# Order of the mixing, of the tiles at the seam and of the last projection's first slices in a two-block kernel

### What is the reference?

```python
h = _rmsnorm(x, pre_g)
proj = h @ w_in           # z_ssm, xbc, dt_raw, q, k, v, f_raw, z_att, g_ssm, g_att
xbc = silu(causal_dwconv(xbc, conv_w, conv_b))   # four taps -> xs, b, c
# state-space branch, chunks of 128 tokens, 4 groups of 4 heads
decay = exp(where(causal, da_cs[l] - da_cs[s], -inf))
y_diag = (c @ b.T * decay) @ (xs * dt)           # "mixing": cb times decay
y_off = (c * exp(da_cs)) @ state_before          # "mixing": c times its decay
y_ssm = rms_norm_by_group((y_diag + y_off + xs * d_skip) * silu(z_ssm))
# attention branch, 16 heads, blocks of 128 queries
o = softmax(q @ k.T * scale + fcum_q - fcum_k, causal) @ v
y_att = o * silu(z_att)
merged = sigmoid(g_ssm) * (y_ssm @ w_branch_ssm) + sigmoid(g_att) * (y_att @ w_branch_att)
x = x + rms_norm(merged @ w_out) * post_g
```

### What does the change do?

Three edits to the plan. The eight mixing multiplications of a group are put directly behind the step with the decays' differences, and the seven units of weaving that stood between them come behind the mixing, in one stretch of ten. The fourth tile of `xbc` of group 0 becomes a plain, column-scaled tile, the fifth with `dtf`; the wait for the normalised activations goes to the first `z2` tile. The first two tiles of `wba` put their first six slices into the last attention units.

```diff
-    out = [("s_rows", g), ("s_silu", g), 3, ("s_ends", g), 5, ("s_turn", g), ("s_decays", g), 7]
-    out += [("s_mix", g, h) for h in range(HPG)] + [3, ("s_kv", g), 12, ("s_y", g), 2, ...
+    out = [("s_rows", g), ("s_silu", g), 3, ("s_ends", g), 5, ("s_turn", g), ("s_decays", g)]
+    out += [("s_mix", g, h) for h in range(HPG)] + [10, ("s_kv", g), 12, ("s_y", g), 2, ...

-        plain = [tile("dtf", n=64, bank=4)] + [t._replace(bank=b) for t, b in zip(x0, (0, 1, 7))]
+        plain = [tile("dtf", n=64, bank=4)] + [t._replace(bank=b) for t, b in zip(x0, (0, 1, 7, 5))]
...
-        rest = [x0[3]] + z2(0) + gs(0)
-        self.weave([24, ("dt_turn",), 16], self.dense([t._replace(bank=b) for t, b in zip(rest, (5, 6, 0, 1, 7))]))
+        rest = z2(0) + gs(0)
+        self.weave([16, ("dt_turn",), 16], self.dense([t._replace(bank=b) for t, b in zip(rest, (6, 0, 1, 7))]))

+        tail = [tile("wba", mt, mov="b", bank=mt % 2) for mt in range(KD)]
...
+            if u == ATT_UNITS - 1:
+                two = [self.dense([t]) for t in tail[:2]]
+                q = two[0][:6]
+            elif u == ATT_UNITS:
+                q = two[1][:6]
...
-        tail = [tile("wba", mt, mov="b") for mt in range(KD)]
-        q = self.dense([t._replace(bank=n % 2) for n, t in enumerate(tail)])
-        q[KD - 1].append(("post_rows",))
+        rest = self.dense(tail[2:])
+        two[0][KD - 1].append(("post_rows",))
         for k, (mt, _) in enumerate(OUT_HOMES):
-            q[(mt + 1) * KD - 1].append(("out_split", k))
-        self.run(q)
+            rest[(mt - 1) * KD - 1].append(("out_split", k))
+        self.run(two[0][6:] + two[1][6:] + rest)

-        return t.kind == "dtf" or (t.kind == "xbc" and t.i == 0 and t.j < 3)
+        return t.kind == "dtf" or (t.kind == "xbc" and t.i == 0)

-            elif t.kind == "xbc" and t.i == 0 and t.j == 3:
+            elif t.kind == "z2" and t.i == 0 and t.j == 0:
                 pe.wait_ge("a_ready", nth["rest", "np", k])
```

More of the change, by code:

```diff
@@ L142, in ssm_steps @@
 def ssm_steps(g):
-    out = [("s_rows", g), ("s_silu", g), 3, ("s_ends", g), 5, ("s_turn", g), ("s_decays", g), 7]
-    out += [("s_mix", g, h) for h in range(HPG)] + [3, ("s_kv", g), 12, ("s_y", g), 2, ("s_gate", g, 0), ("s_gate", g, 1), 8]
+    out = [("s_rows", g), ("s_silu", g), 3, ("s_ends", g), 5, ("s_turn", g), ("s_decays", g)]
+    out += [("s_mix", g, h) for h in range(HPG)] + [10, ("s_kv", g), 12, ("s_y", g), 2, ("s_gate", g, 0), ("s_gate", g, 1), 8]
     return out + [("s_sum", g), 5, ("s_spread", g), 2]
@@ L394, in build @@
         fill = [t._replace(bank=(n + 1) % 2) for n, t in enumerate(fill)]
+        assert len(fill) < ATT_UNITS
+        tail = [tile("wba", mt, mov="b", bank=mt % 2) for mt in range(KD)]
         self.add(("t_rows", 0), ("t_mask", 0), ("gates_back",))
```

### Where does the old version spend its time?

How to read it: one execution, slowest core, us unless ns; L and a number is a source line. 1 busy time by engine, 2 the same in 40 slices (tenths; PEclk the granted TensorE clock), 3 DMA queues, 4 the chain that set the end, 5 groups by cost and what they waited for, 6 DMA issues and landing times.

```text
span 1450.2 us, 17883 instructions
## 1 busy us (share of the span) xinstructions
PE 1382.7 (95%) x7291; PEld 1120.1 (77%) x7291; DVE 723.5 (50%) x1345; ACT 578.9 (40%) x886; POOL 66.9 (5%) x88
## 2 busy tenths in 40 slices
PE   5999998998999999999998999999999999999998
PEld 4787786786778888888886878778787777777787
DVE  2757444734453333333436684765554555555552
ACT  3642325232332232222324546365424556556431
POOL 3004001400000000000001000000000000000000
PEclk9999999999999999999999999999999999999999
DMA  9343234222523333333332423333234333233401
GB/s 357 82 131 102 88 102 131 88 88 61 200 73 88 101 101 88 101 95 93 93 98 80 118 71 119 94 110 102 59 102 131 88 88 88 77 84 88 174 28 46
DMA packets 215948, 148.99 MB, mean 103 GB/s; under 512 B 8101, under 2 KB 202898, under 8 KB 215354
## 3 DMA queue, kind: packets, MB, share of 16 engines
q1 hardware_dynamic: 210544, 133.48, 31.3%
q10 hardware_dynamic: 5322, 14.36, 2.7%
HBM read 144.07 MB, written 3.75 MB: 102 GB/s over the span
## 4 chain that ended last, share of the span: by engine, by line
PE 80%; DVE 10%; ACT 5%; issue 2%; DMA 2%; ACTq 1%; POOL 0%; DVEq 0%
PE bank L848 21%; PE bank L850 20%; PE bank L849 20%; DVE w_lo L1693 2%; PE bank L1141 2%; PE bank L1161 2%; PE bank L886 1%; PE bank L1000 1%; ACT w_hi L1252 1%; DMA s_csB<-row_scratch 1%; PE bank L1150 1%; PE bank L1013 1%; PE bank L1187 1%; PE bank L1185 1%; PE bank L1186 1%
## 5 line engine op out<-in xcount | busy, mean ns | idle before, releaser
L1693 DVE TENSOR_TENSOR w_lo<-raw,w_hi 128x1024 fp32r<-128x1024 f32 (+2 forms) x194 | 236.1, 1221 | 367.0 <-ACT w_hi L1252 366.0
L848 PE MATMUL bank<-a_hi,w_hi 128*128 128x512 f32 (+2 forms) x744 | 301.3, 405 | 5.5 <-DVE a_lo L1683 3.1
L850 PE MATMUL bank<-a_hi,w_lo 128*128 128x512 f32 (+2 forms) x744 | 293.4, 394 | 0.0
L849 PE MATMUL bank<-a_lo,w_hi 128*128 128x512 f32 (+2 forms) x744 | 293.2, 394 | 0.0
L848 PE MATMUL bank<-b_hi,w_hi 128*128 128x512 f32 x616 | 248.9, 404 | 10.0 <-DVE b_lo L1679 4.9
L850 PE MATMUL bank<-b_hi,w_lo 128*128 128x512 f32 x616 | 242.3, 393 | 0.0
L849 PE MATMUL bank<-b_lo,w_hi 128*128 128x512 f32 x616 | 241.8, 392 | 0.0
L1252 ACT ACTIVATE w_hi<-raw 128x1024 fp32r<-128x1024 f32 (+2 forms) x194 | 200.2, 1035 | 83.0 <-PE bank L850 73.1
L848 PEld LDWEIGHTS bank<-a_hi,w_hi 128*128 128x128 f32 (+2 forms) x744 | 140.9, 189 | 40.5 <-issue 11.3
L850 PEld LDWEIGHTS bank<-a_hi,w_lo 128*128 128x128 f32 (+2 forms) x744 | 140.3, 189 | 31.9 <-issue 0.3
L849 PEld LDWEIGHTS bank<-a_lo,w_hi 128*128 128x128 f32 (+2 forms) x744 | 140.9, 189 | 28.0 <-issue 0.3
(11 more groups left out here) (366 smaller groups left out, 1692.3 us busy)
## 6 DMA issues: line engine op xcount, KB each, us to landing
raw<-in_w_in SPq DMA_DIRECT2D x100, 512.0 KB, 3.8
raw<-in_w_ada SPq DMA_DIRECT2D x24, 512.0 KB, 4.2
raw<-in_w_gate SPq DMA_DIRECT2D x22, 512.0 KB, 3.6
raw<-in_w_up SPq DMA_DIRECT2D x22, 512.0 KB, 3.7
early<-in_w_ada SPq DMA_DIRECT2D x16, 512.0 KB, 11.0
raw<-in_w_down SPq DMA_DIRECT2D x16, 448.0 KB, 3.6
raw<-in_w_out SPq DMA_DIRECT2D x8, 512.0 KB, 4.1
late<-in_w_ada SPq DMA_DIRECT2D x8, 512.0 KB, 8.0
```

Source lines behind the costliest of these rows:

```text
L848: mm(o, hi_k, x_hi, start=t.start and first_k, stop=False)
L849: mm(o, hi_k, x_lo, start=False, stop=False)
L850: last = mm(o, lo_k, x_hi, start=False, stop=t.stop and last_k)
L1693: tt(w_lo[s][:, 0:size], raw[s][:, 0:size], w_hi[q][:, 0:size].bitcast(F32), ALU.subtract).then_inc(ev("w_split"), 1)
```

### What were the times without the change?

| | |
|---|---|
| device time, median of 3 runs | 1450.27 us (1442.45 to 1452.37) |
| profiled execution: own time, span | 1451.41 us, 1450.2 us |
| TensorE matmul busy | 1382.7 us (95%), 7291 matmuls |
| VectorE busy | 723.5 us (50%) |
| ScalarE busy | 578.9 us (40%) |
| mean DMA rate | 103 GB/s |
| mean granted TensorE clock | 0.978 of full |
| chain that ended last | TensorE 80%, VectorE 10%, ScalarE 5%, issue 2%, DMA 2% |

### Did it help?

Run time went down by 0.61%.

| | before | after |
|---|---|---|
| device time, median of 16 runs each | 1448.24 us (1442.23 to 1452.97) | 1440.70 us (1434.74 to 1442.65) |
| ratio, 95% interval | | 0.9939 (0.9923 to 0.9955) |
| profiled execution: own time, span | 1451.41 us, 1450.2 us | 1441.42 us, 1440.2 us |
| mean granted TensorE clock | 0.978 | 0.982 |
| chain that ended last: TensorE, VectorE, DMA | 80%, 10%, 2% | 85%, 8%, 0% |

The change makes the kernel 0.6% faster, 8.8 us (0.0061 x 1448.24; by the interval 6.5 to 11.2 us; the two medians lie 7.5 us apart).

What follows compares the result with a forecast made beforehand. The prediction took TensorE, busy for 95% of the span, to bound the kernel. Its terms, 12 - 4 - 1 + 2.5, gave about 9.5 us won: 1441 us, range 1432 to 1450.

Steps and rivals of the forecast that it cites:

- one step, on the seam: On the way to group 0's rows: extra scaling lengthens the VectorE and ScalarE sequence, 1 us lost.
- mixing directly behind the decays' differences in groups 1 to 3: Groups 1 to 3: mixing fills VectorE's 3.6 us gap, TensorE's 2.8 us waits and low clock vanish, about 12 us won.
- Group 0: Group 0: mixing pushes back the convolution's third tap by 5 us, TensorE stops there, about 4 us net lost.
- Seam: Start of the second block: the fifth plain tile covers 4.9 us of waits, but a later bank wait leaves 0 gain.
- Tail: Last attention units: six slices replace an idle 3.2 us, the seventh and eighth then wait; 2.5 us won with the clock.
- The strongest way to the slower side: Group 0's stop grows to 10 us with low clock; weight splits elsewhere stop TensorE by as much as saved: 1458 us.

### Why the prediction came out as it did

The prediction was 1441 us (1432 to 1450), the sum of four terms; 1440.7 us was measured. Three terms were right in mechanism and near in size, and one step, on the seam, went the wrong way by 2 us. That the total came within 0.3 us is in part luck: the prediction counted down from 1450.27 us, the median of three runs, where 16 runs gave 1448.24, and the terms as measured in one profile of each kernel add up to 11.7 us and not 9.5, while the runs themselves differ by 8.8 us (6.5 to 11.2).

Main cause: mixing directly behind the decays' differences in groups 1 to 3. The prediction said that it fills a gap in which VectorE idled 3.6 us, so that TensorE's wait of 2.8 us for the states vanishes, and with it the lower clock behind it, 12 us in all. The three groups took 157.0 us instead of 170.1, 13.1 us less; the waits of 2.77, 2.86 and 2.83 us make 8.5 us of it, and the clock most of the rest (over some 10 us behind the three stops it was 0.83 to 0.86 before and is 1.00 after). Early mixing in these groups alone, with everything else as before, made the kernel 11.9 us faster (ratio 0.9918, 0.9888 to 0.9949), within the intervals no less than the whole change.

Group 0, forecast to lose about 4 us, took 5.0 us longer from its products to its outputs. Some 1.3 us of that came with the seam's edit alone (29.1 us against 27.8 before). Counted from the point where the norm at the start of the second block is summed, the outputs of group 0 started after 92.0 us before, 92.3 us with the seam's edit alone and 96.0 us with the whole change, so about 3.7 us is left for the early mixing. A convolution's third tap stands behind the differences in VectorE's order, and TensorE's fourth tile waits for that tap to free its bank; eight multiplications of 0.6 us were put ahead of it. TensorE stopped for 6.2 us, against 1.5 us there and 2.0 us for the states before, and ran at a mean clock of 0.63 for the next 6.7 us. With the tap put back ahead of the mixing the stop at that tile was 1.6 us, and the outputs of group 0 started 2.5 us earlier; the rest of the loss stayed, as another stop of 2.5 us and a clock of 0.77 behind it. The Trainium skill says of ScalarE's and VectorE's queues (PSUM — Partial Sum Buffer, section Engine vs sequencer instructions) that they are "strict FIFO"; by that rule the tap can't pass the mixing, and the trace agrees: it starts 0.6 us behind the start of the last multiplication.

Seam. That the seam's waits of 4.9 us for the normalised activations would vanish without a gain at the end was right: with the seam's edit alone the kernel took 0.9989 (0.9975 to 1.0003) of the time before. TensorE won 7.95 us up to the turn (transpose) of the time steps, and with the whole change lost 4.1 us of it at the bank that the second tile's taps free, 1.75 us at a clock of 0.81 behind that, and 1.0 us at group 0's products. The step that failed is the 1 us to be lost on the way to group 0's rows because of the extra scaling: the products of group 0 started 1.0 us earlier instead. Two things had been left out. ScalarE had 3.9 us of idling ahead of the last `gs` tile, until TensorE finished that tile; the extra scaling went into this idle time, and the last convolution output that the products need was finished 63.14 us behind the norm's sum, against 63.05 before, 0.1 us later and not 1. And before, TensorE came to the products only 1.2 us after that output was ready, so it could come 1.0 us sooner and now waits 1.0 us there. The load of the rows wasn't late either: it was issued 56.3 us behind the norm's sum, against 57.6 us before, and 1.4 us ahead of the last `gs` activation, which stands before it in the list. What that is worth varied with the time to landing: the load took 6.3 us to land before and less than 5.6 us with the whole change, where the decays' differences began 1.0 us earlier, but 7.9 us with the seam's edit alone, where they began 0.3 us later. Scaling and idle time were not tried apart.

Tail. Forecast was 2.5 us: six slices in place of an idle 3.2 us, less a stop at the seventh and eighth slice. The stretch from the last group to the end shrank by 2.7 us, the stop at the eighth slice was 1.3 us instead of 1.8, and the edit alone gave a ratio of 0.9977 (0.9958 to 0.9997). The clock, 0.64 over the 4.0 us behind the idle time before, stayed at 1.00 over that place.

The strongest way to the slower side had group 0's stop at 10 us with the low clock behind it and new stops at weight splits in the other groups. Stop and low clock together came near the first (6.2 + 2.5 us), but no wait of TensorE for a weight split shows in groups 1 to 3.

### What carries over to other kernels?

When a block of work is moved forward on an engine that runs strictly in order, look at what it moves in front of: here the same move won 4.4 us in each of three groups, where only weight splits five tiles ahead of their use stood behind it, and lost about 4 us in the fourth, where a tap that frees a bank did. Work put into a wait wins only up to the next thing that TensorE needs from an engine which did not get faster: the seam's 7.95 us shrank to 1.0 within some 25 us of its timeline, and with the seam's edit alone to nothing by the outputs of group 0. A short stop should be priced with the granted clock of the stretch behind it, which was about a third of the gain in these three groups (13.1 us less 8.5 us of waits), though it doesn't come behind every stop.

### What was not expected of the hardware?

The lower clock behind a stop does not come every time. In the profile of before, waits of 2.77, 2.86 and 2.83 us were each followed by some 10 us at a mean clock of 0.83 to 0.86; with the tail's edit alone a wait of 2.40 us and one of 2.81 us were followed by 1.00, and one of 2.56 us by 0.84; the wait of 1.97 us in group 0 of before was followed by 1.00, but with early mixing in groups 1 to 3 alone one of 1.90 us in group 0 was followed by 7.4 us at 0.77. At the low level the 128x512 matmuls start every 0.43 us instead of every 0.23 us (they did so from 797.7 to 803.2 us in the kernel before, granted clock 0.50, so 1.2 instead of 2.4 GHz). The Trainium skill describes such falls behind waits in the middle of a kernel (TensorE: Matmul & The Clock Gate, section HAM oscillation — how this bites in real kernels); the trace agrees that they come behind waits and halve the rate. For a comparison of two profiles it means that unedited groups can differ: groups 1 to 3 took 170.1, 168.6 and 166.5 us in three kernels with the same late mixing, and 156.9 to 157.4 us in the three with early mixing.
